# Eight-core hybrid decoder layer: first tile in five pieces, sums and softmax steps moved, activations scaled from the fold, tail in halves

## The chip, the cores and the metric

One Trainium2 chip, all 8 NeuronCores, one launch. Each core has TensorE (PE, matmuls), VectorE (DVE), ScalarE (ACT), GpSimd (POOL) and SyncE (SP, which issues most transfers). The metric is the device time in microseconds of the slowest core.

## The reference

One layer on 512 tokens of width 1024, all in float32:

```
h = x + 1/2 * SwiGLU_1(RMSNorm(x))                    # 1024 -> 2 x 2816 -> 1024
h = h + W_out [ Conv(n) || DiffAttention(n) ]         # n = RMSNorm(h), one W_in
h = h + MemoryCrossAttention(RMSNorm(h), RMSNorm(mem))  # 4 heads of 256, 256 memory tokens
h = h + 1/2 * SwiGLU_2(RMSNorm(h))
y = RMSNorm_final(h)
```

The attention takes the difference of two softmaxes per head (4 heads), causal, with rotary positions; the convolution is causal and depthwise, 31 wide. The inputs are drawn at random.

## The kernel before

**Cores.** The first FFN, the keys and the values are computed for all 512 tokens on every core; from the queries on each core handles its own 64 tokens (OWN), and there is no exchange between cores. x is held transposed, hT [128, 8 chunks, 512]: the 1024 channels are 8 chunks (DC) of 128 partitions.

**Weights.** They stream from HBM once per core as tiles of 1 MB ([128, 2048]), in the order of the list PLAN: gu1 and down1 tiles of the first FFN, conv_g 0, conv_a 0, q 0, conv_g 1, conv_a 1, q 1, k 0, k 1, v 0, v 1, then four tiles each of out, xq, xk, xv, xo, 22 tiles gu2 and 11 tiles down2. SP issues the loads in that order into 9 buffers, later 22, each waiting on w_used until its buffer is free.

**Split products.** For gu1, down1, k and v each operand is taken as a high and a low part: ScalarE writes w_hi (hi_part, L474), VectorE w_lo = w_raw - w_hi (low_part, L838), and a product is three matmuls (L1233 to L1235): hi x hi, lo x hi, hi x lo. ISSUED says at which tile's turn a later tile's parts are made: ISSUED[n] = [n + 2].

**Head.** Tiles 0 and 1 come in four pieces each (FIRST = 4), two chunks per piece, and x in four pieces between those of tile 0. For each piece ScalarE makes n_hi (L484) and w_hi (first_hi, L731), VectorE n_lo (L854) and w_lo (first_lo, L1196). PE runs 28 warm-up matmuls (WARM_UP, L1353) and then starts with chunk 0. Squares of x are made on ScalarE and added up on GpSimd (add_square, L781); the norm is multiplied in after the product. For this PE forms the column sums (token_sums, L1288), ScalarE the root (L500), VectorE the reciprocal and a diagonal (token_norm, sq, L861 and L865), PE spreads it (spread, L1294).

**After the first FFN** the same chain runs again: token_sums(1, 3) behind conv_g 1, spread(1, 3) behind conv_a 1, while VectorE still makes the low parts for k 0, k 1 and v 0 (L838).

**Products for 64 tokens** (own_product, L1240): two chunks share the array, so a result of 512 columns lies in two halves of 128 partitions. It is copied to SBUF (rows: ScalarE L509 for even units, VectorE L937 for odd ones) and turned and folded by PE against fold_1 (fold_rows, L1251 and L1252) into [128, 4 chunks, 64]. add_own (L944) adds it to h_own, own_gain (L952) multiplies by the gain of the next norm into op_b (for xq) or op_a (for gu2), the next products read that, and the norm itself (own_square L537, own_reduce, own_sums, own_root L541, own_inverse) is multiplied in later.

**Attention's end.** PE attends with 4 heads, sums the squares of the result for head pairs (head_sums, both pairs after the second product of out 0), ScalarE takes roots, VectorE o_normed (L850, L927) writes op_a chunks 4 to 7, read from the third out tile on.

**Memory attention.** After xk 3: x_scores(0), fold_query(2) and (3), x_turn(0), x_scores(1), mixing. In between VectorE takes the maximum (x_maximum, L981) and the inverse (x_fold, xfold, L988), ScalarE the exponential (x_exps, L555) behind a table load (L480).

**Tail.** The last unit (down2, 1) is copied by ScalarE in one piece, folded, added, squared, summed with the rest, and y (L1191) is stored in one transfer.

Of the kernel before, what the change touches and what calls it, by code (L numbers as in the profile page):

```python
# [22 lines left out]
ALU = mybir.AluOpType  # L23
# [69 lines left out]

MIXED_BANK = (4, 5, 6, 7, 0, 1, 2, 3)
# [17 lines left out]
WARM_UP = 28  # L112
FIRST = 4

PIECES = 2 * FIRST - 1
# [66 lines left out]
ISSUED = [[n + 2] if n + 2 < AT["conv_g", 0] else [] for n in range(N_TILES)]  # L182

# [12 lines left out]
def hybrid_layer(nc, xT, memT, mem, positions, columns, constants, weights, out):  # L196
    base = (nc.sbuf_base + 63) // 64 * 64

    with ExitStack() as ctx:
# [106 lines left out]
        w_first = [[sem(f"w_first{n}_{p}") for p in range(FIRST - 1)] for n in range(2)]  # L306
        w_hi_act, w_lo_dve, w_used = sem("w_hi_act"), sem("w_lo_dve"), sem("w_used")
        x_landed = [sem(f"x_landed{c}") for c in range(FIRST)]
# [7 lines left out]
        chunk_squared = sem("chunk_squared")  # L316
# [17 lines left out]
        o_sq_done, o_stat, o_std, o_scaled = map(sem, ("o_sq_done", "o_stat", "o_std", "o_scaled"))  # L334
        own_added, own_gained, own_sq, own_parts, own_stat, own_std = map(sem, (
# [11 lines left out]
        y_done = sem("y_done")  # L347
# [44 lines left out]
        def first_piece(p):  # L392

            return slice(p * TILE // FIRST, (p + 1) * TILE // FIRST)

        def piece_landed(n, p):

            return w_first[n][p] if p < FIRST - 1 else w_landed[n]

# [10 lines left out]
        def _(sp):  # L410
# [31 lines left out]
            def load_piece(n, p):  # L442
                cols = first_piece(p)
                sp.dma_start(w_raw[n][:, cols], weights[n][:, cols]).then_inc(piece_landed(n, p), 16)
# [7 lines left out]
            for p in range(FIRST):  # L452
# [12 lines left out]
            sp.wait_ge(y_done, 1)  # L465
            sp.dma_start(out.rearrange("(c p) t -> p c t", p=P), y[:, :, :]).then_inc(y_stored, 16)
            sp.wait_ge(y_stored, 16)

        @block.scalar
        def _(act):  # L470
# [107 lines left out]
            def ffn2_step(step, n):  # L578

                if step % 2 == 0:  # L580
                    half = step // 2
                    if 0 <= half - 1 < UNITS_2 and half % 2 == 1:
                        copy_rows("gu2", half - 1, n - 1)
# [6 lines left out]
            def after(kind, i, n):  # L590
# [48 lines left out]
                elif kind == "v" and i == 1:  # L639
# [21 lines left out]
                    o_square(0)  # L661
                    o_square(1)
                    o_root(0)
# [18 lines left out]
                elif kind == "xk":  # L682
                    if i == 0:
                        act.wait_ge(mem_spread, 1)
                        act.activation(mem_r[:, :], bank[:, 3, 0:M], ACT.Copy).then_inc(mem_r_copied, 1)
                    copy_rows("xk", 2 * i, n)
                    if i in (1, 2):
                        xk_copy(i - 1)
                    if i == 3:

                        load_table(ACT.Exp)
                        x_exps(0)
                        xk_copy(2)
# [24 lines left out]
                elif kind == "down2":  # L718
# [986 lines left out]
```

## Time and profile before

| | |
|---|---|
| median of 3 runs | 593.5 us (592.33 to 622.65) |
| profiled execution, time | 591.45 us |
| its span, slowest core (7) | 589.7 us |
| spans of the 8 cores | 587.0 to 589.7 us |
| PE busy | 575.6 us (98%) |
| VectorE, ScalarE, GpSimd busy | 269.6, 172.7, 115.3 us |
| read from HBM | 105.38 MB per core |

The profile is of one execution. Times in it count from the span's start. PE's matmuls overlap, and their ends are modelled. An engine's wait is given in brackets behind the instruction that waited, with what released it.

### The profile page before, as it was taken

Reading aid. Unit: us, or ns where it says so; the run is one execution under the profiler, and the core shown is the slowest. Engines: PE = TensorE matmul, PEld = TensorE weight load, DVE = VectorE, ACT = ScalarE, POOL = GpSimd, SP = SyncE. Lnnn points to the kernel's source line nnn. Section 1 sums busy time; section 2 is a strip of 40 time slices with the busy share of each in tenths; the row PEclk is TensorE's granted clock in tenths of the full one; section 3 lists DMA queues with packets and bytes.
Section 4 is the critical chain, followed back from the end, with each engine's and each line's share of the span. In section 5 each row is a group of like instructions: output and inputs, shape, how many; then the busy total and the mean of one; then the engine's idle time right before and its main releaser. Section 6 shows DMA issues by size and latency. Waiting matters only on the chain.

```text
span 589.7 us, 7645 instructions; the slowest of 8 cores (587.0 to 589.7 us)
## 1 busy us (share of the span) xinstructions
PE 575.6 (98%) x3290; PEld 425.9 (72%) x3290; DVE 269.6 (46%) x348; ACT 172.7 (29%) x236; POOL 115.3 (20%) x71
## 2 busy tenths in 40 slices
PE   8999999999999999999999999999999998999995
PEld 8777888888888888888888888647867357644442
DVE  2647665454353454344444534982942433132212
ACT  3734422232222312222213311761035323122120
POOL 1599997000000000000000000527800000000000
PEclk9999999999999999999999999999999999999999
DMA  7997132231231221322211312695469999999991
GB/s 195 329 321 260 72 144 71 78 137 71 83 131 72 103 111 71 123 92 73 71 72 71 143 71 81 226 303 183 140 215 342 323 342 345 347 334 326 334 345 46
DMA packets 18596, 106.14 MB, mean 180 GB/s; under 512 B 2817, under 2 KB 3969, under 8 KB 6658
## 3 DMA queue, kind: packets, MB, share of 16 engines
q1 hardware_dynamic: 18560, 105.65, 52.5%
q8 instruction: 26, 0.43, 0.3%
q14 instruction: 8, 0.07, 0.0%
q10 hardware_dynamic: 2, 0.00, 0.0%
HBM read 105.38 MB, written 0.26 MB: 179 GB/s over the span
## 4 chain that ended last, share of the span: by engine, by line
PE 88%; DVE 6%; DMA 2%; ACT 2%; issue 1%; SPq 0%; DVEq 0%; ACTq 0%
PE bank L1233 22%; PE bank L1235 22%; PE bank L1234 22%; PE bank L1240 15%; PE bank L1251 5%; DMA hT<-in_xT 2%; DVE n_lo L854 2%; DVE w_lo L838 2%; PE bank L1252 1%; PE bank L1298 1%; PE bank L1299 1%; DVE hT L1056 1%; PE bank L1294 0%; ACT w_hi L474 0%; DVE o_r L850 0%
## 5 line engine op out<-in xcount | busy, mean ns | idle before, releaser
L1233 PE MATMUL bank<-n_hi,w_hi 128*128 128x512 f32 x384 | 151.0, 393 | 2.7 <-DVE w_lo L1196 2.0
L1235 PE MATMUL bank<-n_hi,w_lo 128*128 128x512 f32 x384 | 149.5, 389 | 0.0
L1234 PE MATMUL bank<-n_lo,w_hi 128*128 128x512 f32 x384 | 149.5, 389 | 0.0
L838 DVE TENSOR_TENSOR w_lo<-w_raw,w_hi 128x2048 fp32r<-128x2048 f32 (+1 forms) x36 | 85.8, 2387 | 34.3 <-ACT w_hi L474 34.3
L474 ACT ACTIVATE w_hi<-w_raw 128x2048 fp32r<-128x2048 f32 (+1 forms) x36 | 66.7, 1858 | 70.8 <-PE bank L1235 68.1
L1233 PEld LDWEIGHTS bank<-n_hi,w_hi 128*128 128x128 f32 x384 | 72.1, 188 | 19.8 <-issue 2.1
L1235 PEld LDWEIGHTS bank<-n_hi,w_lo 128*128 128x128 f32 x384 | 72.1, 188 | 15.2
L1234 PEld LDWEIGHTS bank<-n_lo,w_hi 128*128 128x128 f32 x384 | 72.1, 188 | 15.0 <-issue 0.2
L1233 PE MATMUL bank<-h_hi,w_hi 128*128 128x512 f32 x176 | 68.5, 389 | 0.0
L1234 PE MATMUL bank<-h_lo,w_hi 128*128 128x512 f32 x176 | 68.5, 389 | 0.0
L1235 PE MATMUL bank<-h_hi,w_lo 128*128 128x512 f32 x176 | 68.5, 389 | 0.0
L1240 PE MATMUL bank<-w_raw,op_a 128*64 128x512 f32 x240 | 55.6, 593 | 0.8 <-DVE op_a L952 0.4
L778 POOL COPY ss<-gate 128x512 f32<-128x512 f32 x1 | 0.6, 611 | 268.8 <-ACT gate L494 268.8
L1033 DVE TENSOR_TENSOR up<-bank,r_bc 128x512 f32<-128x512 f32 x22 | 15.2, 689 | 74.5 <-PE bank L1235 74.5
L1056 DVE SCALAR_TENSOR_TENSOR hT<-bank,hT 128x512 f32<-128x512 f32 x48 | 31.9, 685 | 28.6 <-PE bank L1235 28.6
L602 ACT ACTIVATE h_hi<-hf 128x512 fp32r<-128x512 f32 x22 | 13.9, 632 | 93.5 <-DVE hf L1036 93.5
L1234 PEld LDWEIGHTS bank<-h_lo,w_hi 128*128 128x128 f32 x176 | 33.0, 188 | 6.9
L1235 PEld LDWEIGHTS bank<-h_hi,w_lo 128*128 128x128 f32 x176 | 33.0, 188 | 6.9
L1233 PEld LDWEIGHTS bank<-h_hi,w_hi 128*128 128x128 f32 x176 | 33.0, 188 | 6.8
L600 ACT ACTIVATE gate<-gate 128x512 f32<-128x512 f32 x22 | 13.9, 632 | 74.5 <-DVE gate L1031 74.5
L1240 PEld LDWEIGHTS bank<-w_raw,op_a 128*64 128x64 f32 x240 | 17.9, 137 | 23.9 <-issue 23.8
L830 POOL TENSOR_TENSOR taps_x<-u_win,par 128x992 f32<-128x992 f32 x8 | 24.7, 3126 | 17.6 <-ACT u_win L633 14.8
(214 smaller groups left out, 664.8 us busy)
## 6 DMA issues: line engine op xcount, KB each, us to landing
w_raw<-in_weights SPq DMA_DIRECT2D x93, 1024.0 KB, 14.7
hT<-in_xT SPq DMA_DIRECT2D x4, 512.0 KB, 9.5
w_raw<-in_weights SPq DMA_DIRECT2D x8, 256.0 KB, 11.8
memT_raw<-in_memT SPq DMA_DIRECT2D x1, 1024.0 KB, 24.7
w_raw<-in_weights SPq DMA_DIRECT2D x2, 512.0 KB, 3.8
mem_raw<-in_mem SPq DMA_DIRECT2D x1, 1024.0 KB, 10.7
const<-in_constants SPq DMA_DIRECT2D x1, 416.5 KB, 14.3
out_yT<-y SPq DMA_DIRECT2D x1, 256.0 KB, 2.6
```

What stands on the lines that cost most here:

```text
L474: act.activation(w_hi[HI_SLOT[n]][:, 0:w], w_raw[RAW_SLOT[n]][:, 0:w], ACT.Copy).then_inc(w_hi_act, 1)
L600: act.activation(gate[:, i % 2, :], gate[:, i % 2, :], ACT.Silu).then_inc(silu_done, 1)
L602: act.activation(h_hi[:, i % H_SLOTS, :], hf[:, i % 2, :], ACT.Copy).then_inc(h_hi_done, 1)
L830: pool.tensor_tensor(taps_x[m % len(taps_x)][:, :, :], windows, taps, ALU.mult).then_inc(taps_done, 1)
L838: dve.tensor_tensor(w_lo[s][:, 0:w], w_raw[s][:, 0:w], w_hi[HI_SLOT[n]][:, 0:w].bitcast(F32), ALU.subtract).then_inc(w_lo_dve, 1)
L1033: dve.tensor_tensor(up[:, b, :], bank[:, gu1_banks(i)[1], :], r_bc[:, :], ALU.mult).then_inc(up_scaled, 1)
L1056: dve.scalar_tensor_tensor(out=hT[:, c, :], in0=bank[:, 4 + j, :], scalar=0.5, in1=hT[:, c, :], op0=ALU.mult, op1=ALU.add).then_inc(hT_rea ...
L1233: pe.matmul(dst, w[0], x[0], start=first, stop=False)
L1234: pe.matmul(dst, w[0], x[1], start=False, stop=False)
L1235: return pe.matmul(dst, w[1], x[0], start=False, stop=last)
L1240: return pe.matmul(dst[half, :], x, w, start=c < 2, stop=c >= count - 2)
L1251: pe.matmul(dst[0:OWN, :], w[:, 0:OWN], x, start=start, stop=stop)
```

## The change

- **Head.** CUTS replaces FIRST: tile 0 and x come in five pieces (chunk 0, chunk 1, chunks 2-3, 4-5, 6-7), tile 1 in four as before. 22 warm-up matmuls instead of 28. The parts of tile 3 are made right after those of tile 2, at tile 0's turn (ISSUED). The last three squares are added up by VectorE (late_squares), and GpSimd adds them in one.
- **Behind FFN1.** token_sums(1, 3) moves from the end of conv_g 1 to the middle of conv_a 1, spread(1, 3) from the end of conv_a 1 to the start of k 0.
- **Head sums.** head_sums(0) directly behind the attention, head_sums(1) in out 0; out 2 waits for the first pair, and for the second after two products. ScalarE: o_root(0) ahead of o_square(1).
- **Activations.** own_gain_ahead makes h x gain during out and xo; own_gain_chunks adds fold x gain chunk by chunk from PSUM; add_own comes later. PE waits for each chunk (own_gained). The first gu2 tiles run in the order of GU2 (unit 0 and 1, first halves, then second halves).
- **Memory softmax.** The table load of Exp ahead of copy_rows, x_maximum(0) ahead of VectorE's copy_rows, xk_copy(2) ahead of x_exps(0).
- **Tail.** The last unit's copy, fold, addition, square, sum and store in two halves each, y in two transfers.

The diff, cut to its core:

```diff
+GU2 = [(0, 0), (1, 0), (0, 1), (1, 1)] + [divmod(i, 2) for i in range(4, FC)]
+LAST_FOLD = (5, 6)
-WARM_UP = 28
-FIRST = 4
-
-PIECES = 2 * FIRST - 1
+WARM_UP = 22
+
+CUTS = ((0, 1, 2, 4, 6, DC), (0, 2, 4, 6, DC))
+
+PIECES = len(CUTS[0]) + len(CUTS[1]) - 3
 ISSUED = [[n + 2] if n + 2 < AT["conv_g", 0] else [] for n in range(N_TILES)]
+ISSUED[0:2] = [[2, 3], []]
...
-            for p in range(FIRST):
-
-                sp.dma_start(hT[:, 2 * p:2 * p + 2, :], x_view[:, 2 * p:2 * p + 2, :]).then_inc(x_landed[p], 16)
+            for p in range(len(CUTS[0]) - 1):
+
+                c0, c1 = CUTS[0][p:p + 2]
+                sp.dma_start(hT[:, c0:c1, :], x_view[:, c0:c1, :]).then_inc(x_landed[p], 16)
                 load_piece(0, p)
...
-            sp.wait_ge(y_done, 1)
-            sp.dma_start(out.rearrange("(c p) t -> p c t", p=P), y[:, :, :]).then_inc(y_stored, 16)
-            sp.wait_ge(y_stored, 16)
+            y_view = out.rearrange("(c p) t -> p c t", p=P)
+            for b in range(2):
+                sp.wait_ge(y_done, b + 1)
+                sp.dma_start(y_view[:, 4 * b:4 * b + 4, :], y[:, 4 * b:4 * b + 4, :]).then_inc(y_stored, 16)
+            sp.wait_ge(y_stored, 32)
...
                     o_square(0)
+                    o_root(0)
                     o_square(1)
-                    o_root(0)
                     o_root(1)
...
+                    if i == 3:
+                        load_table(ACT.Exp)
                     copy_rows("xk", 2 * i, n)
                     if i in (1, 2):
                         xk_copy(i - 1)
                     if i == 3:
-
-                        load_table(ACT.Exp)
+                        xk_copy(2)
                         x_exps(0)
-                        xk_copy(2)
                         xk_copy(3)
...
-                        copy_rows("down2", 1, n)
-                        own_square(2, 1)
+
+                        act.wait_ge(w_used, n + 1)
+                        act.wait_ge(folded, UNIT["down2", 1] - 1)
+                        for t in range(2):
+                            cols = slice(2 * t * P, 2 * (t + 1) * P)
+                            act.activation(rows[:, 1, cols], bank[:, rows_bank(("down2", 1)), cols],
+                                           ACT.Copy).then_inc(last_rows, 1)
+                        for t in range(2):
+                            act.wait_ge(own_added, 6 + t)
+                            act.activation(squares[:, 4 + 2 * t:6 + 2 * t, :], h_own[:, 4 + 2 * t:6 + 2 * t, :],
+                                           ACT.Square).then_inc(own_sq, 1)
...
+                if phase == 0 and chunk >= DC - 3:
+                    if chunk == DC - 1:
+
+                        pool.wait_ge(late_squares, 2)
+                        pool.wait_ge(ss_done, DC - 3)
+                        pool.tensor_tensor(ss[:, :], ss[:, :], square_of(0, DC - 2), ALU.add).then_inc(ss_done, 3)
+                    return
...
+            def own_gain_ahead(phase):
+
                 if phase == 0:
                     dve.wait_ge(own_copied, 1)
+                else:
+                    dve.wait_ge(own_added, 2)
+                dve.tensor_tensor((op_b, op_a)[phase][:, :, :], h_own[:, :, :], gain((G_XATTN, G_FFN2)[phase], 0, DC),
+                                  ALU.mult).then_inc(gained_ahead, 1)
+
+            def own_gain_chunks(phase, b):
+
+                dst, g, unit = (op_b, op_a)[phase], (G_XATTN, G_FFN2)[phase], (("out", "xo")[phase], b)
+                dve.wait_ge(folded, UNIT[unit] + 1)
+                dve.wait_ge(gained_ahead, phase + 1)
+                for k in range(4):
+                    c = 4 * b + k
+                    dve.scalar_tensor_tensor(out=dst[:, c, :], in0=folded_out(unit)[:, k, :],
+                                             scalar=par[:, g + c:g + c + 1], in1=dst[:, c, :], op0=ALU.mult,
+                                             op1=ALU.add).then_inc(own_gained, 1)
...
                 elif kind == "out":
-                    if i == 3:
+                    if i == 0:
+                        own_gain_ahead(0)
+                    elif i == 3:
+                        own_gain_chunks(0, 0)
+                        copy_rows("out", 1, n)
                         add_own(0, 0, 1.0)
-                        copy_rows("out", 1, n)
                 elif kind == "xq":
                     if i == 0:
+                        own_gain_chunks(0, 1)
                         add_own(0, 1, 1.0)
...
+                    if i == 3:
+                        x_maximum(0)
                     copy_rows("xk", 2 * i + 1, n)
...
+                        for t in range(2):
+                            dve.wait_ge(last_folded, t + 1)
+                            c0, cols = 4 + 2 * t, slice(2 * t * OWN, 2 * (t + 1) * OWN)
+                            dve.scalar_tensor_tensor(out=h_own[:, c0:c0 + 2, :],
+                                                     in0=bank[:, LAST_FOLD[t], cols].rearrange("p (c q) -> p c q", c=2),
+                                                     scalar=0.5,
+                                                     in1=h_own[:, c0:c0 + 2, :], op0=ALU.mult,
+                                                     op1=ALU.add).then_inc(own_added, 1)
...
+                        for b in range(2):
+                            dve.tensor_tensor(y[:, 4 * b:4 * b + 4, :], gained[:, 4 * b:4 * b + 4, :], each(own_r[:, :], 4),
+                                              ALU.mult).then_inc(y_done, 1)
...
+            dve.wait_ge(chunk_squared, DC - 1)
+            late = square_of(0, DC - 2)
+            dve.tensor_tensor(late, late, square_of(0, DC - 1), ALU.add).then_inc(late_squares, 1)
+            dve.wait_ge(late_squares, 1)
+            dve.tensor_tensor(late, late, square_of(0, DC - 3), ALU.add).then_inc(late_squares, 1)
...
                     last_tokens(n, i, 1)
-                    if i:
-                        token_sums(1, 3)
                 elif kind == "conv_a":
-                    last_tokens(n, i, 2)
-                    if i:
+                    last_tokens(n, i, 2, (lambda: token_sums(1, 3)) if i else None)
+                elif kind == "k":
+                    if i == 0:
                         pe.wait_ge(const_landed, 16)
                         pe.wait_ge(col_std, 2)
                         spread(1, 3)
-                elif kind == "k":
...
                             attend(h)
+                        head_sums(0)
                 elif kind == "out":
                     if i == 0:
                         pe.wait_ge(u_silu, CC)
                     elif i == 2:
-                        pe.wait_ge(o_scaled, 2)
+                        pe.wait_ge(o_scaled, 1)
...
-                    if i < 2:
-                        pe.wait_ge(own_gained, 2 + i + 1)
...
+                    b, half = GU2[i]
+                    own_tile(n, ("gu2", b), half, op_a,
+                             (lambda: fold_rows("xo", 1)) if i == 0 else None, DC if i < 4 else None)
```

## Rows read from the trace of the kernel before

**Rows 1.** The page of the slowest core: busy time of each engine.
```profile
PE 575.6 (98%) x3290; PEld 425.9 (72%) x3290; DVE 269.6 (46%) x348; ACT 172.7 (29%) x236; POOL 115.3 (20%) x71
```
**Rows 2.** The view of the cores: span and mean granted clock.
```profile
core 5: 589.6 us, clock 0.994
core 7: 589.7 us, clock 0.998
```
**Rows 3.** Waits of PE, core 7: releaser; us in total, times, longest.
```profile
PE bank L1251 <- DVE xfold L988: 1.2, 1, 1.2
PE bank L1251 <- ACT rows L509: 1.1, 2, 0.7
PE bank L1251 <- ACT squares L537: 1.1, 1, 1.1
...
PE bank L1233 <- DVE w_lo L838: 0.7, 1, 0.7
PE bank L1294 <- DVE sq L865: 0.7, 1, 0.7
PE bank L1240 <- DVE op_a L952: 0.4, 2, 0.2
PE bank L1240 <- DVE op_a L927: 0.4, 1, 0.4
...
PE bank L1240 <- DVE op_b L952: 0.2, 1, 0.2
```
**Rows 4.** Waits of PE, core 5.
```profile
PE bank L1233 <- DVE w_lo L1196: 2.1, 1, 2.1
...
PE bank L1233 <- DVE w_lo L838: 0.2, 1, 0.2
```
**Rows 5.** Timeline of PE, core 7, first 40 us: start, duration, instruction, wait.
```profile
1.02 9.46 PE L1353 MATMUL bank<-ones 128*128 128x128 f32 x56 [1.02 <-POOL small L755]
...
10.79 0.39 PE L1235 MATMUL bank<-n_hi,w_lo 128*128 128x512 f32 x1
11.02 0.40 PE L1233 MATMUL bank<-n_hi,w_hi 128*128 128x512 f32 x1
...
13.90 0.47 PE L1233 MATMUL bank<-n_hi,w_hi 128*128 128x512 f32 x1 [0.66 <-DVE w_lo L1196]
...
18.22 0.47 PE L1233 MATMUL bank<-n_hi,w_hi 128*128 128x512 f32 x1 [1.33 <-DVE w_lo L1196]
...
38.57 1.02 PE L1294 MATMUL bank<-sq,ones 128*128 128x512 f32 x2
```
**Rows 6.** Timeline of ScalarE, core 7, first 20 us.
```profile
12.40 0.63 ACT L731 ACTIVATE w_hi<-w_raw 128x512 fp32r<-128x512 f32 x1 [2.01 <-DMA w_raw<-in_weights]
15.30 1.34 ACT L484 ACTIVATE n_hi<-hT,par 128x512 fp32r<-128x512 f32 x2 [2.27 <-DMA hT<-in_xT]
```
**Rows 7.** Stretches of core 5: busy us and instructions, clock, DMA share, GB/s.
```profile
12.00:13.00 1.00, 1.00 (x4) 0.81 (x3) 0.28 (x1) 1.00 (x2) 0.00 (x0) 0.50 1.06 410
```
**Rows 8.** Timeline of VectorE, core 7, low parts in two places.
```profile
31.11 3.21 DVE L838 TENSOR_TENSOR w_lo<-w_raw,w_hi 128x2048 fp32r<-128x2048 f32 x1
...
385.94 7.09 DVE L838 TENSOR_TENSOR w_lo<-w_raw,w_hi 128x2048 fp32r<-128x2048 f32 x3
```
**Rows 9.** Timeline of VectorE, core 7, the end.
```profile
585.95 0.69 DVE L1191 TENSOR_TENSOR y<-gained,own_r 128x512 f32<-128x512 f32 x1
```
**Rows 10.** Timeline of VectorE, core 7, behind the fold of out 0.
```profile
464.40 0.42 DVE L944 SCALAR_TENSOR_TENSOR h_own<-bank,h_own 128x256 f32<-128x256 f32 x1 [3.50 <-PE bank L1252]
```
**Rows 11.** Timeline of ScalarE, core 7, the memory softmax.
```profile
488.00 1.28 ACT L480 ACT_TABLE_LOAD   x1
```
**Rows 12.** Timeline of ScalarE, core 7, the last copy of rows.
```profile
581.77 0.60 ACT L509 ACTIVATE rows<-bank 128x512 f32<-128x512 f32 x1 [6.85 <-PE bank L1240]
```
**Rows 13.** Stretches of core 7, the end of the loads.
```profile
577.00:578.00 1.00, 1.00 (x8) 0.29 (x4) 0.00 (x0) 0.00 (x0) 0.00 (x0) 1.00 0.06 25
```
**Rows 14.** Stretches of core 7, the first loads.
```profile
9.00:10.00 1.00, 1.00 (x12) 1.00 (x11) 1.00 (x3) 0.95 (x3) 0.00 (x0) 1.00 0.84 80
```

More of the change, by code:

```diff
@@ L582, in ffn2_step @@
                     if 0 <= half - 1 < UNITS_2 and half % 2 == 1:
-                        copy_rows("gu2", half - 1, n - 1)
+                        copy_rows("gu2", half - 1, n - 1 if half > 1 else n)
                     if 0 <= half - 3 < UNITS_2:
@@ L736, in _ @@
             act.wait_ge(par_landed, 16)
-            for p in range(FIRST):
+            for p in range(len(CUTS[0]) - 1):
                 act.wait_ge(x_landed[p], 16)
-                for c in (2 * p, 2 * p + 1):
+                for c in chunks_of(0, p):
                     gained_hi(c, G_FFN1)
                 first_hi(0, p)
-            for p in range(FIRST):
+            for p in range(len(CUTS[1]) - 1):
                 first_hi(1, p)
-                for c in (2 * p, 2 * p + 1):
+                for c in chunks_of(1, p):
                     if c in SQUARED[0]:
@@ L951, in own_gain @@
                 dve.wait_ge(own_added, 2 * phase + b + 1)
-                dve.tensor_tensor((op_b, op_a, gained)[phase][:, c0:c0 + 4, :], h_own[:, c0:c0 + 4, :],
-                                  gain((G_XATTN, G_FFN2, G_FINAL)[phase], c0, 4), ALU.mult).then_inc(own_gained, 1)
+                dve.tensor_tensor(gained[:, c0:c0 + 4, :], h_own[:, c0:c0 + 4, :], gain(G_FINAL, c0, 4),
+                                  ALU.mult).then_inc(own_gained, 1)
             def own_reduce(phase, b):
@@ L1199, in _ @@
             dve.wait_ge(par_landed, 16)
-            for p in range(FIRST):
-                for c in (2 * p, 2 * p + 1):
+            for p in range(len(CUTS[0]) - 1):
+                for c in chunks_of(0, p):
                     gained_lo(c, G_FFN1, c + 1)
@@ L1322, in attend, with head_sums @@
                 last.then_inc(pv_done, 1)
-            def head_sums():
-                for p in range(2):
-                    pe.wait_ge(o_sq_done, p + 1)
-                    sum_over_partitions(bank[:, p, 0:P], [o_sq[:, p * P:(p + 1) * P]]).then_inc(o_stat, 1)
+            def head_sums(p):
+                pe.wait_ge(o_sq_done, p + 1)
+                sum_over_partitions(bank[:, p, 0:P], [o_sq[:, p * P:(p + 1) * P]]).then_inc(o_stat, 1)
             def own_sums(phase):
@@ L1595, in use @@
                     if i == FC // 2 - 1:
-                        fold_rows("down2", 1)
-                        pe.wait_ge(own_parts, 5)
-                        pe.wait_ge(own_sq, 6)
-                        sum_over_partitions(bank[:, 0, 0:OWN], [sq_parts[:, 0, :]] + [squares[:, c, :] for c in range(4, DC)]
-                                            ).then_inc(own_stat, 1)
+                        for t in range(2):
+                            pe.wait_ge(last_rows, t + 1)
+                            for c in (2 * t, 2 * t + 1):
+                                last = halved(bank[:, LAST_FOLD[t], c * OWN:(c + 1) * OWN],
+                                              rows[:, 1, c * P:(c + 1) * P], fold_1, True, True)
+                            last.then_inc(last_folded, 1)
+                        pe.wait_ge(own_parts, 5)
+                        halved(bank[:, 0, 0:OWN], ones, sq_parts[:, 0, :], True, False)
+                        for c in range(4, DC):
+                            if c % 2 == 0:
+                                pe.wait_ge(own_sq, 6 + (c - 4) // 2)
+                            last = halved(bank[:, 0, 0:OWN], ones, squares[:, c, :], False, c == DC - 1)
+                        last.then_inc(own_stat, 1)
             pe.wait_ge(consts_set, 2)
```

71 lines of the change are left out of this document (37 added, 34 removed).

## The prediction

> **What bounds the kernel now.** I read the page first: TensorE (PE) is busy 575.6 of 589.7 us [rows 1]. No other engine is near that, so the time is PE's own work plus its idle time, and a change that takes no matmul away can win only from some 14 us. Next the view of the cores: the slowest are cores 7 and 5 [rows 2], and the time is that of the slowest. Then the waits of PE on core 7 [rows 3] and two of core 5 [rows 4]. They are the list of everything that can be won; each entry is one place of the program. A wait costs 0.16 us more than its row says: pipelined matmuls start 0.23 us apart and show 0.39 us of duration [rows 5], so a matmul without a wait would have started 0.16 us before the modelled end of the last one. Last the start, the softmax and the end engine by engine. The profiled execution took 591.45 us: its span of 589.7 and 1.75 around it. The median of the runs shown is 593.5, 2.05 above it; the sum is made on the profiled one and carried over.
>
> **The first tile in five pieces, fewer warm-up matmuls.** Chunk 0 and chunk 1 of x and of the first tile come in transfers of their own, so the first product can start once chunk 0 is there. The 28 warm-up matmuls (56 records, 9.46 us from 1.02) become 22, which ends them near 8.5 instead of 10.5 [rows 5], and chunk 0 should be ready by then, since both single pieces are half of what landed before. But look at what ends PE's waits after it. Chunk 2 starts at 13.90 because ScalarE waited until 12.40 for the weights of chunks 2 and 3; chunk 4 starts at 18.22 because x's chunks 4 and 5 landed at 15.28 [rows 5, 6]. Ahead of both stand the same bytes in the new order, and their pieces are cut as before. So I take both gates where they are: PE starts 1.7 us earlier and waits 1.7 us longer, gain 0. From 18.22 on nothing of the first two tiles is waited for. The warm-up matmuls run ahead of a gate, so their removal is worth nothing either.
> The bounds: on core 5 PE waited 2.1 us for its first weights [rows 4] and then had a granted clock of 0.50, the 1.2 GHz level, for about 4 us [rows 7]: matmuls twice as far apart, 9 in the time of 17, some 1.9 us lost. In the new order the wait ahead of chunk 2 is 13.90 - 8.5 - 12 x 0.23 = 2.6 us on core 7. A fall there costs from 0 (it ends before 18.22) to 1.9 us (on a core where chunk 2's gate is the last). The other end is a gain of 1.9: core 5 starts its first products before its clock falls. Both are far from each other; I take 0, which is what the gates of core 7 say.
> The Trainium skill (TensorE: Matmul & The Clock Gate, Part 1) says that the array's clock is low by default and that activity releases it; the fall on core 5 agrees. By that rule the longer wait in front of chunk 2 is a risk, the second rival below.
>
> **The split of tile 3 moved ahead of the first tile's epilogue** (ISSUED). Tile 3's high and low parts are now made directly behind those of tile 2, ahead of everything that ScalarE and VectorE do after tile 0. That takes away PE's wait for w_lo of L838: 0.73 + 0.16 = 0.9 us on core 7 [rows 3], 0.2 + 0.16 = 0.35 on core 5 [rows 4]. What is queued behind it: on VectorE the diagonal with the norms, for which PE's spread waits. VectorE started tile 2's low part at 31.11 and took 3.21 us [rows 8]; a second one ends at 37.5, reciprocal and diagonal near 38.5, and PE came to the spread at 38.57 [rows 5]. So it costs 0 by 0.1 us; with a later landing of tile 3 it could cost 1. I take 0. The same edit's last squares are added by VectorE instead of GpSimd: two additions of 0.69 [rows 9] in VectorE's idle time ahead of 31.11, nothing on the path of core 7.
>
> **Sums behind FFN1.** PE waits 0.7 + 0.16 = 0.9 us for the diagonal (sq, L865) [rows 3]. Before it VectorE has three low parts, 7.09 us from 385.94 to 393.0 [rows 8], so what is late is its queue, not the sums; moving the column sums two products back (they then end near 390.5) costs nothing. The spread goes behind q 1 (four products of two matmuls, 1.9 us), which covers the wait: gain 0.9. Its readers on VectorE have the conv product ahead of them and lose nothing.
>
> **Head sums apart.** The sums of head pair 0 go right behind the attention, those of pair 1 stay in out 0, and the third out tile waits for one pair at a time. The wait for op_a (L927), 0.4 + 0.16 = 0.55, goes; the second sum may wait 0.15 for its square, since ScalarE now has a root ahead of it. Gain 0.4.
>
> **Activations scaled straight from the fold.** Before: fold, addition (0.42 us at 464.40 [rows 10]), gain, then PE. Now h x gain lies ready (made in VectorE's idle time), and four instructions of 64 columns each add fold x gain. 512 columns take 0.69 [rows 9] and 256 take 0.42 [rows 10], so an instruction is about 0.15 us and 0.00105 per column, 0.22 for 64 columns. The first chunk is there 0.2 us behind the fold instead of 0.85, and the next ones come faster than PE's products (0.46 us each, two matmuls). So the waits for op_b (0.2 + 0.16) and both for op_a at L952 (0.4 + 0.32) go [rows 3]; for the second one the order of the four first gu2 tiles helps, as the second half of the chunks is now read two tiles later. What pays: copy_rows("out", 1) and ("xo", 1) stand behind 0.9 us instead of 0.85, and PE comes 0.36 earlier, so it waits about 0.1 at each fold; the additions, squares and partial sums end some 0.4 later, covered by a tile. Gains 0.3 and 0.65. Bounds: if each small instruction takes as long as one of 256 columns (0.42), the copies are 0.8 late twice and the sums behind them 0.6 late twice.
> The Trainium skill (VectorE: DVE Perf Modes, section on the TRN2 errata) says that every SBUF-source instruction pays a fixed extra and that many small tiles pay it each: a rule against this edit, rival 3.
>
> **Memory softmax ahead of copies.** PE waits 1.2 + 0.16 = 1.4 us for xfold [rows 3]. The table load of Exp, 1.28 us from 488.00 [rows 11], stands in that chain, behind the copy of rows that itself waits for a fold. It moves ahead, where ScalarE waits for PE's scores, and the maximum goes ahead of VectorE's copy. The exponential could start at 488.0 + 1.28 at the earliest; now only xk_copy(2), some 0.2, stands behind 488.00: it starts 1.1 to 1.2 us earlier, and VectorE's small chain ends about 0.25 behind PE's last fold. Gain 1.15. The other wait there, for ScalarE's rows, stays (0.4 of the 1.1; the longest, 0.7, is the tail's).
>
> **The tail in halves.** Behind the last product: copy of rows from 581.77 (0.60) [rows 12], fold, addition, square (PE waits 1.1 us [rows 3]), sums, root, reciprocal, y (0.69 from 585.95 [rows 9]), store. In halves the second half of a stage runs beside the first half of the next: about 0.15 from the fold, 0.15 from the addition, 0.15 from square and sums, and 0.25 at y, whose second half ends as early as one of 0.69 but whose first half is already being stored. Gain 0.7; bounds 0.2 (each half costs its fixed part, two stores) and 1.0.
>
> **Sum.** Core 7: 0.9 + 0.9 + 0.4 + 0.3 + 0.65 + 1.15 + 0.7 = 5.0 us, to 584.7. Core 5: 0.55 less, 4.45, to 585.15, the slowest. So 589.7 - 585.15 = 4.55 us: 591.45 becomes 586.9, and on the basis of the median 593.5 becomes 588.9.
>
> **Rivals.**
> 1. *Weights become the end.* From 455 us on the edits bring PE 2.5 us forward while the loads run at their limit. On core 7 the loads drain in the stretch 577 to 578 [rows 13], and the last tile's first product is 8 x 0.23 = 1.9 us before 581.77 [rows 12], near 579.9. Slack 1.9 to 2.4 against 2.5: up to 0.6 us given back on this core; against it, other cores' loads end earlier. Time 589.5. Chance 0.12.
> 2. *The clock falls in the longer wait of the head*, as on core 5 [rows 7], on a core that becomes the slowest: + 1.9 less the 0.3 by which such cores lie lower now. 590.5. For: 2.6 us of waiting against the 2.1 that preceded the fall. Against: on core 7 most of it is over before 18.22. Chance 0.2.
> 3. *Small instructions cost their fixed part.* The 0.95 of the scaled activations turn into a loss of about 1: 590.8. Against: 0.42 for 256 columns leaves little fixed part. Chance 0.1.
> 4. *The head pays.* Pieces land earlier too and core 5's fall is gone, so the slowest core wins 1 to 2 more: 587.3. Chance 0.12.
> 5. *Slower than before.* The first weights come slowly: 80 GB/s for core 7 in the stretch from 9 to 10 [rows 14]. Two more transfers of half the size now stand ahead of x's chunks 4 and 5. If each of the two small weight pieces meets such a stretch of 3 us, chunk 4's piece lands up to 6 us later, and beyond 18.22 each microsecond is one of the span: 588.9 + 6 = 594.9. It decides from a slip of 4.6 us on. Chance 0.03.
> 6. *The moved waits only come back* elsewhere (the change does not do what it says in the middle): half of the sum, 591.2. Chance 0.05.
>
> **How the numbers follow.** The forecast, 588.9, has 0.38. The range reaches from rival 4's lower side to past rivals 2, 3 and 6, with a microsecond for the spread of the runs (592.3 and 593.5 before): 586.0 to 592.5. 2% is 11.9 us, about what a measurement of this kernel can tell from no change. All waits together are about 14 us, so faster by over 2% has 0.01; a slip of 12 us in the head 0.01; within 2% 0.98.
>
> **What would show it.** Right: PE's list of waits has no sq, no op_b, no op_a, no w_lo L838 left, xfold at 0.2 or less; chunks 2 and 4 still start near 14 and 18 on the slow cores, with a longer wait ahead of them. Wrong: a granted clock of 0.50 behind 12 us on several cores; waits for rows at the two fold places of over 0.3; a wait of the last down2 tiles for a transfer; chunk 4's start under 17 on all cores.

## The result and the profile after

The changed kernel takes **589.23 us** (median of 5 runs, 588.92 to 589.85) against 592.3 for the kernel before (median of the four that count, from 591.6). The ratio is 0.9941, 95% interval 0.9922 to 0.9959: 3.5 us less. The prediction said 588.9, made on a median of 593.5; its own sum was 4.55 us. In some executions of any kernel a die runs at a lower clock for its whole length; such executions and cores are left out of every number here. Where a second number helps, it is the mean span of all cores that are left, over all runs of a kernel: 589.1 (standard error 0.1) before, 585.7 (0.2) after.

The page of the slowest core, busy time of each engine, answers to [rows 1]:

```profile
PE 574.5 (98%) x3278; PEld 421.0 (72%) x3278; DVE 278.0 (47%) x367; ACT 173.6 (30%) x239; POOL 111.2 (19%) x69
```

The view of the cores, against [rows 2]:

```profile
core 5: 587.2 us, clock 0.995
...
core 7: 588.0 us, clock 0.999
```

The profiled execution took 589.85 us, its span 588.0: 1.7 us less than the span before, although the time as a median fell by 3.1. The profiled execution before was a short one (591.45 where the medians are 592.3 and 593.5), the one after the longest of its five. So the traces are compared place by place, and the size is taken from the runs.

The waits of PE on core 7 (releaser; us in total, times, longest), against [rows 3]:

```profile
PE bank L1309 <- DMA w_raw<-in_weights: 3.3, 4, 1.2
PE bank L1302 <- DVE w_lo L1260: 3.1, 2, 2.7
PE bank L1425 <- POOL small L776: 1.0, 1, 1.0
PE bank L1320 <- ACT rows L740: 0.5, 1, 0.5
PE bank L1320 <- ACT rows L521: 0.4, 1, 0.4
PE bank L1320 <- DVE v L950: 0.3, 1, 0.3
PE bank L1320 <- ACT squares L744: 0.3, 1, 0.3
```

xfold, sq, op_a (both), op_b and the w_lo of tile 3 are gone, and the wait for squares fell from 1.1 to 0.3: every wait that the edits aimed at. The first line is new. In the trace of the kernel before no core waits for a transfer of weights behind the head; now all eight cores do, 1.0 to 3.3 us in total, 2.2 on average.

PE's timeline at both ends of core 7 (start, duration, instruction, wait) says where:

```profile
1.02 7.90 PE L1425 MATMUL bank<-ones 128*128 128x128 f32 x44 [1.02 <-POOL small L776]
8.68 0.47 PE L1302 MATMUL bank<-n_hi,w_hi 128*128 128x512 f32 x1
...
14.43 0.47 PE L1302 MATMUL bank<-n_hi,w_hi 128*128 128x512 f32 x1 [2.75 <-DVE w_lo L1260]
...
570.69 1.94 PE L1309 MATMUL bank<-w_raw,hid 128*64 128x512 f32 x8 [0.52 <-DMA w_raw<-in_weights]
573.83 1.94 PE L1309 MATMUL bank<-w_raw,hid 128*64 128x512 f32 x8 [1.20 <-DMA w_raw<-in_weights]
576.78 1.94 PE L1309 MATMUL bank<-w_raw,hid 128*64 128x512 f32 x8 [1.02 <-DMA w_raw<-in_weights]
579.26 1.94 PE L1309 MATMUL bank<-w_raw,hid 128*64 128x512 f32 x8 [0.54 <-DMA w_raw<-in_weights]
```

Now the lead: the start of the same PE instruction in both traces of core 7.

| place | before | after | lead | gained since the row above | forecast |
|---|---|---|---|---|---|
| spread of the head | 38.57 | 38.40 | 0.17 | 0.17 | 0 |
| turn of q behind FFN1 | 409.81 | 407.73 | 2.08 | 1.91 | 1.8 |
| first xq tile | 465.43 | 462.37 | 3.06 | 0.98 | 0.7 |
| own_sums(0) | 469.35 | 466.43 | 2.92 | -0.14 | |
| x_turn(0) | 490.53 | 486.42 | 4.11 | 1.19 | 1.15 |
| xv | 502.19 | 498.18 | 4.01 | -0.10 | |
| own_sums(1) | 522.34 | 517.64 | 4.70 | 0.69 | 0.65 |
| first down2 product | 561.10 | 556.43 | 4.67 | -0.03 | |
| last tile's first product | 579.84 | 579.26 | 0.58 | **-4.09** | 0 |
| end of the span | 589.7 | 588.0 | 1.7 | 1.1 | 0.7 |

The edits won 4.67 + 1.1 = 5.8 us on this core, more than the 5.0 of the sum, and the last tiles gave 4.1 back. The rows of the waits account for 3.3 + 4 x 0.16 = 3.9 of it.

The stretches of core 7 (busy us and instructions of PE, PEld, DVE, ACT, POOL, clock, DMA share, GB/s), first before:

```profile
430.00:440.00 10.00, 10.00 (x57) 5.45 (x56) 3.94 (x15) 3.47 (x7) 0.00 (x0) 1.00 0.54 167
440.00:570.00 130.00, 126.91 (x1252) 72.16 (x1252) 37.66 (x92) 37.79 (x82) 0.00 (x0) 1.00 1.00 335
570.00:575.00 5.00, 5.00 (x38) 1.98 (x36) 1.16 (x3) 0.42 (x1) 0.00 (x0) 1.00 0.98 360
575.00:580.00 5.00, 5.00 (x26) 1.72 (x24) 0.90 (x2) 0.00 (x0) 0.00 (x0) 1.00 0.18 75
```

then after:

```profile
430.00:440.00 10.00, 10.00 (x56) 5.47 (x56) 4.88 (x19) 4.61 (x9) 0.00 (x0) 1.00 0.87 246
440.00:570.00 130.00, 129.14 (x1278) 69.32 (x1277) 40.11 (x102) 36.94 (x81) 0.00 (x0) 1.00 1.00 333
570.00:575.00 5.00, 3.29 (x16) 0.97 (x16) 0.93 (x2) 0.23 (x1) 0.00 (x0) 1.00 0.90 300
575.00:580.00 5.00, 3.44 (x16) 0.83 (x14) 0.00 (x0) 0.00 (x0) 0.00 (x0) 1.00 0.07 29
```

The DMA engines are full (share 1.00) for 130 us in both, so in that stretch the loads can't speed up when PE does. Both kernels move 47.4 MB in these 150 us (sum of length times rate). The stream starts earlier (246 for 167 GB/s is 0.8 MB, 2.4 us of streaming) and then runs a trifle slower. What ends it is the last stretch: 29 GB/s at a share of 0.07, where one engine of 16 is 0.06.

That the stream starts earlier and ends no earlier is no accident of core 7. Counted from the packets of 8 KB in the traces, on average of the eight cores, the point from which 44 tiles were still to land was reached at 433.6 before and 431.9 after, the last packet ended at 576.0 before and 577.4 after (576.4 in a second execution of the changed kernel). So the last 44 tiles took 142.4 us before and 145.4 and 144.2 after. PE started on the last tile 1.8 to 3.6 us behind its last packet before, and 0.3 to 0.4 behind it after, on every core: before, each core had slack; now each one is released by its last packet.

The DMA view of that stretch, cut into 40 slices, shows it better:

```profile
DMA  3141101010010100101001010100100000000000
GB/s 131 66 197 66 66 0 66 0 66 0 0 66 0 66 0 0 66 0 66 0 0 66 0 66 0 66 0 0 66 0 0 0 0 0 0 0 0 0 0 0
```

Single packets of 8 KB, one every 0.3 us, the last of them over at 578.9. The last three tiles become whole 2.5 to 3.0 us apart (PE starts on them at 573.83, 576.78 and 579.26). The trace records 16 landings for a tile, one for each part of it. Of each of the last five tiles 15 parts landed within 2.5 us on this core and the sixteenth 3.0 to 3.8 us behind them, about the time of a tile in the full stream (3.1 at 333 GB/s). That looks like one engine that lags and brings the rest alone. It is at its worst here: on the other seven cores the last part of the last tile came 0.1 to 1.1 us behind the one before it, and their PE waited all the same. [rows 13] has the same thin end (0.06, 25 GB/s), but nobody waited for it: PE came later.

### The profile page after: what moved, and what is told of

Same layout as the page of the kernel before. It is cut to its first block, busy times and chain, and to the rows that moved or that the text cites. A ratio compares the mean times of both kernels' runs of the same rounds, so it can differ in the third digit from the quotient of the medians.

```text
span 588.0 us, 7649 instructions; the slowest of 8 cores (584.4 to 588.0 us)
## 1 busy us (share of the span) xinstructions
PE 574.5 (98%) x3278; PEld 421.0 (72%) x3278; DVE 278.0 (47%) x367; ACT 173.6 (30%) x239; POOL 111.2 (19%) x69
## 4 chain that ended last, share of the span: by engine, by line
PE 89%; DMA 8%; SPq 1%; DVE 0%; ACT 0%; issue 0%; DVEq 0%; ACTq 0%
PE bank L1302 22%; PE bank L1304 22%; PE bank L1303 22%; PE bank L1309 11%; DMA w_raw<-in_weights 8%; PE bank L1320 5%; PE bank L1348 2%; PE bank L1321 1%; SPq L453 1%; PE bank L1371 1%; PE bank L1372 1%; SPq L460 0%; PE bank L1367 0%; PE bank L1361 0%; PE bank L1474 0%
## 5 line engine op out<-in xcount | busy, mean ns | idle before, releaser
L1302 PE MATMUL bank<-n_hi,w_hi 128*128 128x512 f32 x384 | 151.3, 394 | 3.1 <-DVE w_lo L1260 3.1
L614 ACT ACTIVATE h_hi<-hf 128x512 fp32r<-128x512 f32 x22 | 13.9, 632 | 94.5 <-DVE hf L1080 94.5
L612 ACT ACTIVATE gate<-gate 128x512 f32<-128x512 f32 x22 | 13.9, 632 | 74.2 <-DVE gate L1075 74.2
L1309 PEld LDWEIGHTS bank<-w_raw,op_a 128*64 128x64 f32 x240 | 16.0, 137 | 24.0 <-issue 23.6
L858 POOL TENSOR_TENSOR taps_x<-u_win,par 128x992 f32<-128x992 f32 x8 | 24.7, 3124 | 16.7 <-ACT u_win L645 13.9
```

What stands on the lines that cost most here:

```text
L612: act.activation(gate[:, i % 2, :], gate[:, i % 2, :], ACT.Silu).then_inc(silu_done, 1)
L614: act.activation(h_hi[:, i % H_SLOTS, :], hf[:, i % 2, :], ACT.Copy).then_inc(h_hi_done, 1)
L858: pool.tensor_tensor(taps_x[m % len(taps_x)][:, :, :], windows, taps, ALU.mult).then_inc(taps_done, 1)
L1302: pe.matmul(dst, w[0], x[0], start=first, stop=False)
L1309: return pe.matmul(dst[half, :], x, w, start=c < 2, stop=c >= count - 2)
```

## The experiments

Times are medians of the executions that count. The kernels were timed in three groups, each on one chip; a (2) or (3) names the second and third. The ratio is to the kernel before in the same group.

| kernel | executions | time | ratio, interval | mean span of cores |
|---|---|---|---|---|
| middle edits undone | 5 | 589.1 | 0.9942, 0.9925 to 0.9960 | 585.9 |
| six gu2 tiles load half | 4 | 586.1 | 0.9898, 0.9862 to 0.9933 | 583.3 |
| both of these | 3 | 590.1 | 0.9952, 0.9932 to 0.9971 | 585.9 |
| last tile in four transfers | 4 | 589.9 | 0.9947, 0.9928 to 0.9967 | 585.0 |
| changed kernel again (2) | 2 | 589.7 | none of before counts | 585.1 |
| four pieces, 28 warm-ups (2) | 5 | 589.0 | | 585.3 |
| order of ISSUED as before (2) | 4 | 590.0 | | 585.8 |
| sums behind FFN1 as before (2) | 2 | 589.8 | | 585.8 |
| last three tiles in four (3) | 4 | 591.6 | 0.9977, 0.9933 to 1.0022 | 586.4 |
| 30 warm-ups (3) | 9 | 590.0 | 0.9953, 0.9917 to 0.9988 | 585.8 |
| both of these (3) | 10 | 591.2 | 0.9975, 0.9946 to 1.0004 | 586.9 |
| tail as before (3) | 5 | 590.0 | 0.9956, 0.9929 to 0.9983 | 586.1 |

**Is the given-back time the loads' doing?** First the changed kernel without its middle edits: head sums, scaled activations and memory softmax as before (the diffs from here on are cut to their core).

```diff
-                            attend(h)
-                        head_sums(0)
+                            attend(h)
...
-                        own_gain_chunks(0, 0)
-                        copy_rows("out", 1, n)
-                        add_own(0, 0, 1.0)
+                        add_own(0, 0, 1.0)
+                        copy_rows("out", 1, n)
...
-                    if i == 3:
-                        load_table(ACT.Exp)
                     copy_rows("xk", 2 * i, n)
```

> The changed kernel without its middle edits (head sums, scaled activations with the gu2 order, memory softmax as before). Theory A, the loads end the kernel: those edits only brought TensorE 2.6 us forward to wait for weights, so nothing is lost: 589.2 to 589.7 us (ratio to before 0.994), the waits for w_raw on core 7 fall from 3.9 to about 1.3 us. Rival B, each stage counts in full and the waits for weights are a property of this execution: 2.6 us slower than the changed kernel, 591.8.

589.1, no slower than the changed kernel, as theory A had it, and no core waits for weights any more (1.3 us had been expected to stay on core 7). PE's waits on its slowest core:

```profile
PE bank L1276 <- DVE w_lo L1234: 3.0, 2, 2.6
PE bank L1294 <- DVE xfold L1015: 1.2, 1, 1.2
PE bank L1399 <- POOL small L775: 1.0, 1, 1.0
PE bank L1294 <- ACT rows L739: 0.5, 1, 0.5
PE bank L1283 <- DVE op_a L979: 0.4, 2, 0.2
```

The wait of 1.2 for xfold is back and nothing comes of it: it stands where the 3.3 for weights stood. Edits that won 2.9 us of lead on core 7 (0.98 + 1.19 + 0.69) are worth nothing to the time.

Then the stream made shorter. In this kernel and the next, six gu2 tiles load only their first half, so the products of their second halves run on what lies in the buffer: 3 MB less, 9 us of streaming, PE's work unchanged.

```diff
-                sp.dma_start(w_raw[s][:, 0:width(n)], weights[n][:, 0:width(n)]).then_inc(w_landed[s], 16)
+                w = width(n) // 2 if PLAN[n][0] == "gu2" and 14 <= PLAN[n][1] < 20 else width(n)
+                sp.dma_start(w_raw[s][:, 0:w], weights[n][:, 0:w]).then_inc(w_landed[s], 16)
```

> The changed kernel, but the six tiles gu2 14 to 19 load only their first half (3 MB less; the other half of their products reads what the buffer held before). Theory A: the stream ends some 9 us earlier, no wait for w_raw is left, each core gets its 1.3 to 3.9 us back, the slowest ends near 584.4: 586.0 us. Rival B (the waits are not for bytes, but for the issue order or a fixed latency): 589.2, the last tile still waits about 0.5 us on each core.

586.1, 3.1 below the changed kernel (2.5 by the ratios, 2.4 in the mean span). The loads are over ahead of 570 and PE never stops; stretches of its slowest core:

```profile
565.00:570.00 5.00, 5.00 (x40) 1.81 (x36) 1.12 (x2) 0.20 (x1) 0.00 (x0) 1.00 0.52 198
570.00:575.00 5.00, 5.00 (x26) 1.66 (x24) 0.94 (x2) 0.42 (x1) 0.00 (x0) 1.00 0.01 3
```

**And are the middle edits worth their sum when the loads are out of the way?** The two edits together:

> Middle edits undone and the same 3 MB left out. Theory A: with the stream out of the way the middle edits are worth their full 2.6 us, so this one is 2.6 us slower than the light one: 588.6. Rival C (the middle edits are worth less than the leads read from the trace): less than 1.5 us slower.

590.1, 4.0 above the kernel with the short stream alone, where 2.6 was expected (mean span 2.6 more). With full loads the same edits made no difference, with short ones they do.

The traces say it more sharply than the times, if PE's way is cut in three at the instructions of the table of leads: from the spread of the head to the turn of q, from there to the first down2 product, from there to the end of the span. Mean of the cores that count, in us:

| kernel | spread to q | q to down2 | down2 to end |
|---|---|---|---|
| before | 371.1 | 151.3 | 28.7 |
| changed | 369.3 | 148.9 | 30.2 |
| changed, second execution | 369.2 | 148.8 | 29.5 |
| middle edits undone | 369.3 | 151.3 | 27.5 |
| six gu2 tiles load half | 369.2 | 148.7 | 27.5 |
| both of these | 369.2 | 151.3 | 27.5 |
| order of ISSUED as before | 369.7 | 148.7 | 28.9 |
| sums behind FFN1 as before (4 cores) | 370.2 | 148.7 | 29.5 |
| tail as before | 369.2 | 148.7 | 30.0 |

The early moves are worth 1.8, the middle edits 2.6, the tail 1.2 (28.7 to 27.5 where nothing waits for weights), and of these 5.6 us the loads take 2.7 and 2.0 back in the two executions of the changed kernel. In the three kernels that wait for no weights what lies behind the spread is the same on all eight cores within 0.3 us, so there the head alone decides which core is slowest. That is also where the 4.0 comes from: in the profiled executions the slowest core of the kernel with both edits came to its spread at 40.3, that of the kernel with the short stream at 38.7, which is 1.6 on top of the 2.6.

**Can the end be had back by smaller transfers?** First the last down2 tile in four transfers, each product waiting for its own quarter.

```diff
+                if n in w_last:
+                    for k in range(4):
+                        cols = slice(k * 4 * P, (k + 1) * 4 * P)
+                        sp.dma_start(w_raw[s][:, cols], weights[n][:, cols]).then_inc(w_last[n][k], 16)
+                    return
...
+                        if n in w_last:
+                            pe.wait_ge(w_last[n][k], 16)
```

> The changed kernel with the last down2 tile loaded in four pieces, TensorE waiting for each. Theory A: behind the last byte only one product of 0.46 us stands instead of four of 1.86, so 1.4 us faster than the changed kernel where the last tile is waited for: 587.9. Rival D (smaller transfers and three more issues make the stream later): no gain, 589.2 or more.

A miss: 589.9 where 587.9 was expected. The last tile's own wait went, but on its slowest core those for the three tiles ahead of it stayed (0.4, 1.3 and 0.6 us). (Its mean span, 585.0, is the lowest of the kernels with full loads, so a small gain is not excluded.) So the last three tiles:

> The changed kernel with its last three down2 tiles loaded in four transfers each; a product waits only for its own quarter. Theory A (the stream of weights sets the end, and PE waits for whole tiles although most of each has landed): the wait of 1.3 us ahead of the last tile but one goes too, PE ends about 1 us behind the last quarter's landing instead of 2 to 3, 0.7 to 1.3 us less than the changed kernel (589.2): 588.2. Theory B (the end is set by the drain of the stream and by the head of the slowest core; smaller transfers only move the waits around, as with the last tile alone): 589.2 within 0.4.

591.6, and by the ratios (0.9977 for 0.9941) 2 us slower than the changed kernel, though the intervals overlap, where 0.7 to 1.3 were to be won. Theory A fell. What can be read comes from the kernel that had 30 warm-ups as well. Stretches of its core 7:

```profile
570.00:575.00 5.00, 5.00 (x36) 1.80 (x34) 1.49 (x4) 0.42 (x1) 0.00 (x0) 1.00 0.99 255
575.00:580.00 5.00, 4.14 (x12) 1.15 (x12) 0.00 (x0) 0.00 (x0) 0.00 (x0) 1.00 0.81 277
```

The wait of PE fell from 3.3 to 0.8 there and the thin stream is gone, but the last packet ends later: at 578.7 on average of the eight cores, for 577.4 and 576.4 in the two executions of the changed kernel. A quarter's rows are 2 KB long instead of 8. In the first stretch they moved 255 GB/s at a share of 0.99, in the second 277 at 0.81, so one stretch proves nothing. Over all packets of the eight cores one of 2 KB took 0.111 us on average, 0.44 for 8 KB, and one of 8 KB took 0.393: 13% longer for the same bytes. On 3 MB, 9 us of streaming, that is 1.2 us, an estimate that fits what was lost; no run separates it from the greater number of transfers.

**The head.** Does its new cut do anything? Four pieces and 28 warm-up matmuls again, all else changed:

```diff
-CUTS = ((0, 1, 2, 4, 6, DC), (0, 2, 4, 6, DC))
+CUTS = ((0, 2, 4, 6, DC), (0, 2, 4, 6, DC))
-WARM_UP = 22
+WARM_UP = 28
```

> The changed kernel with tile 0 in four pieces and 28 warm-up matmuls as before; all else kept. Theory A, the gates of chunks 2 and 4 set the head and the fifth piece only lengthens a wait: no difference, 589.2. Rival E, the longer wait and the smaller transfers cost: the spread near 38 us came 0.55 us later in the mean of the cores in the changed kernel (38.12 against 37.57), so this one is 0.5 us faster, 588.7, with fewer cores whose clock falls behind 12 us.

589.0 against 589.7, the mean span of the cores 585.3 against 585.1: the five pieces win nothing that can be measured.

The clock of the head differs from core to core. In the changed kernel cores 5 and 6 had a granted clock of 0.50 (the 1.2 GHz level) from 12 to 14 us, here core 5:

```profile
12.00:14.00 2.00, 2.00 (x5) 1.54 (x6) 0.80 (x2) 1.56 (x3) 0.00 (x0) 0.50 1.05 401
14.00:16.00 2.00, 1.12 (x5) 0.59 (x4) 1.98 (x4) 1.82 (x4) 0.00 (x0) 0.96 1.06 400
```

PE had waited 2.3 us for its first weights there, so this is not the fall ahead of chunk 2 that the prediction feared. Cores 2 and 7 waited 2.7 us ahead of chunk 2 and kept 1.00. More warm-up matmuls shorten that wait:

```diff
-WARM_UP = 22
+WARM_UP = 30
```

> The changed kernel with 30 warm-up matmuls instead of 22: they end near 11 instead of 8.9 us, and the pause ahead of chunk 2 (14.4) shrinks from over 2 us to some 0.6. Theory A (the clock falls because of that pause): no core shows 0.50 between 12 and 18 us any more; the cores that had it gain up to 1.9 us at their spread, 0.3 to 0.8 of it in the time of the slowest core: 588.7. Theory B (the pause was hidden, the gates of chunks 2 and 4 or the loads set the end anyway): 589.2 within 0.4. Theory C (the warm-up now stands ahead of chunk 0 on early cores): up to 1 us slower, 590.

590.0, ratio 0.9953 against 0.9941: no gain, theory B or C. Of eight cores one still fell, core 2, behind a wait of 1.9 us, and it was the slowest (590.6 against 582.7 to 586.7):

```profile
14.00:16.00 2.00, 1.43 (x5) 1.20 (x6) 1.25 (x3) 1.58 (x3) 0.00 (x0) 0.82 1.05 406
16.00:18.00 2.00, 2.00 (x6) 1.51 (x6) 1.98 (x4) 1.82 (x4) 0.00 (x0) 0.50 1.04 303
```

Both mends together, meant to beat the changed kernel, don't:

> Both edits together: the last three tiles in four transfers and 30 warm-up matmuls. If each of the two theories A holds, their gains add: 587.6. If only the loads at the end count: 588.2. If neither: 589.2 within 0.4.

591.2. Here cores 1, 4 and 7 fell to between 0.51 and 0.62 behind waits of 1.8 to 2.1 us, and these are its three slowest (588.4, 589.1, 589.4, the others 583.1 to 587.0).

Taken over the twelve traces in which all cores count, the clock fell on 28 of 64 cores in the eight executions with 22 warm-up matmuls, and on 6 of 32 in the four with 28 or 30; the spread stood at 38.1 on average in the first, at 37.7 in the second. So the new head seems to cost some 0.4 us, near what so few executions can tell.

**The early moves one by one.** The order of ISSUED as before:

```diff
-ISSUED[0:2] = [[2, 3], []]
```

> The changed kernel with tile 3's parts made at tile 1's turn as before. Theory A: this place lies ahead of the stream of loads that ends the kernel, loads and products move together, so the wait for w_lo is back and its 0.35 to 0.9 us count in full: 589.9. Rival F, everything that TensorE gains is given back at the end: 589.2.

590.0 against 589.7; the mean span rises by 0.7. The wait for the low part is back, 0.2 us on every core, and the way from the spread to q is 0.5 longer. The span beyond that is not this edit's: in the profiled execution five cores fell to a clock of 0.50 and the spread came at 38.8, for 38.0 in the changed kernel of the same group. The sums behind FFN1 as before:

```diff
-                    last_tokens(n, i, 2, (lambda: token_sums(1, 3)) if i else None)
+                    last_tokens(n, i, 2)
```

with the sums at the end of conv_g 1 and the spread at the end of conv_a 1.

> The changed kernel with the sums behind FFN1 where they were. Theory A: ahead of the stream as well, the wait for the diagonal of 0.9 us is back and counts in full: 590.1. Rival F: 589.2.

589.8, mean span 0.7 more. The wait for the diagonal is back, 0.7 us on every core, and spread to q is 1.0 longer. What the two edits are worth on PE is clear from the traces; what of it reaches the time is not: both differences of the times are near what the runs can tell, and neither theory A nor rival F is excluded.

**The tail.** In one piece again:

```diff
-                        for t in range(2):
-                            cols = slice(2 * t * P, 2 * (t + 1) * P)
-                            act.activation(rows[:, 1, cols], bank[:, rows_bank(("down2", 1)), cols],
-                                           ACT.Copy).then_inc(last_rows, 1)
+                        copy_rows("down2", 1, n)
+                        own_square(2, 1)
```

> The changed kernel with the end of the kernel before: copy, addition, square, y and store of the last unit in one piece each. Theory A (the tail lies behind everything, loads too, so nothing can give it back): slower than the changed kernel by the 0.9 to 1.0 us read from the two traces, 590.1; PE waits once for the squares, 1.1 us. Theory B (halves cost as much as they hide): 589.2 within 0.3.

590.0, ratio 0.9956 against 0.9941: 0.9 us more, as expected, though the intervals overlap, so the times alone don't show it. Its trace does. ScalarE and VectorE on its slowest core:

```profile
579.88 0.60 ACT L519 ACTIVATE rows<-bank 128x512 f32<-128x512 f32 x1 [10.31 <-PE bank L1289]
```

```profile
584.06 0.69 DVE L1235 TENSOR_TENSOR y<-gained,own_r 128x512 f32<-128x512 f32 x1
```

and the same two places of the changed kernel:

```profile
581.24 0.66 ACT L740 ACTIVATE rows<-bank 128x256 f32<-128x256 f32 x2 [11.01 <-PE bank L1309]
```

```profile
584.57 0.76 DVE L1254 TENSOR_TENSOR y<-gained,own_r 128x256 f32<-128x256 f32 x2
```

From the copy to y 4.18 us in one piece, 3.33 in halves; from the copy to the end of the span (587.8, 588.0) 7.9 and 6.8.

## Why the prediction was right, and where not

**The time** was within 0.4 us, and by the ratio the change won 3.5 us for the 4.55 of the sum. Every wait went as listed, but three errors met in it, and the 0.4 us are luck. The parts were reckoned too small in sum, what is given back far too small, and the sum was set on a median of 593.5 where the one it is compared with is 592.3: from 592.3 it would have said 587.8.

- *The bound.* PE and its waits: right for the kernel before. It doesn't hold for the changed kernel, where every core's last tile is released by its load.
- *The head at 0.* Right on core 7 (0.17 of lead), a little too good on the average of the cores, whose spread came at 38.1 for 37.6. The gates held only in part: chunk 2 started at 14.43 behind a wait of 2.75 (forecast 13.9 and 2.6), but chunk 4 had no wait on core 7.
- *ISSUED and FFN1*, 1.8: 1.9 together on core 7, 1.8 on average. Undone one at a time they are 0.5 and 1.0, so 0.3 of it has no edit to its name.
- *Head sums and scaled activations*, 0.7 and 0.65: 0.98 and 0.69. Four instructions of 64 columns took 0.86 us, 0.215 each, for the 0.22 worked out from [rows 9, 10]. **Rival 3**, the fixed part of small instructions, is refuted for this size. The fixed extra that the Trainium skill (VectorE: DVE Perf Modes, section on the TRN2 errata) puts on each is no more here than those 0.15 us of the estimate.
- *Memory softmax*, 1.15: 1.19. The table load ran at 479.26, in ScalarE's idle time.
- *The tail*, 0.7: 1.1 of span, past the bound of 1.0. From the copy to y 0.85 was won where 0.45 had been counted (fold, addition, square and sums), from y to the end of the span the 0.25 that had been counted.
- *Rival 1*, weights become the end, was the mechanism, with a price of at most 0.6 us and a chance of 0.12. It cost 4.1 on core 7. **The step that failed** is "from 455 us on the edits bring PE 2.5 us forward while the loads run at their limit", with its slack of 1.9 to 2.4. Two terms were mis-sized. All 4.67 us of lead count, not the 2.5 won behind 455: the sum let the loads end earlier by what was won ahead of them. They did start earlier (2.4 us of streaming on core 7), but the last packet came 0.9 us later. And the slack was smaller: PE starts on a tile some 0.4 us after its last packet (578.9, 579.26), so before it was 579.84 - 578.0 - 0.4 = 1.4, and 0.9 of that went because the last packet now came at 578.9 instead of 578.0. Some 0.5 was left (4.67 - 4.09).
- *Rival 2*, the clock: it fell on cores 5 and 6, not on core 7, and neither was the slowest. (The "about 4 us" of core 5's fall are not in [rows 7], which is a stretch of 1 us; the trace has 0.50 from 12 to 14 and 0.64 from 14 to 16.) Its test, "0.50 behind 12 us on several cores", came true, its price of 1.6 us did not show: such cores reached 587.2 and 587.1. But the risk is real: in nine of the twelve traces the slowest core is one whose clock fell in the head, and 22 warm-up matmuls saw more such cores than 28 or 30. That the profiled execution was spared is in part luck.
- *Rival 4*: no gain of the head. *Rival 5*: no head slipped by anything near the 4.6 us that it needed; the largest slip was core 1's, 35.88 to 38.06. *Rival 6*: the waits did not come back in the middle; they came back at the end, as rival 1.

**What stays open.** Why the stream takes longer when it starts earlier: by 3.0 and 1.8 us for the last 44 tiles in the two executions of the changed kernel, and by 1.7 with the middle edits undone. Whether it is one and the same DMA engine that lags on core 7, since the landings do not name it. No kernel was tried that keeps rows of 8 KB and spreads the last tiles otherwise.

## What to carry to other kernels

Ahead of summing waits, look for a resource whose share is 1.00 from somewhere to the end: from there on it can't follow another engine that comes earlier. Don't count on its end moving with its start either; here it did not, and all lead won on PE ahead of the last transfer was capped by the slack there. Read that slack core by core from the last tile's landing and not from the bulk, since a thin stream (here one sixteenth of the DMA share) can carry the last tiles. An edit behind the last transfer, as the tail is here, keeps its worth when those ahead of it lose theirs. And where the time is that of the slowest core, compare stretches between two instructions in the trace: they showed gains of 1.2 and 2.6 us clearly where the times were near their noise.

## What the runs showed of the hardware

- With eight cores streaming 1 MB tiles, a core gets 329 to 336 GB/s at a DMA share of 0.99 to 1.00, and that held for 130 us (kernel before and changed kernel).
- The end of a core's stream can be ragged: 29 GB/s at a share of 0.07 for the last stretch of core 7, the sixteenth part of each of the last five tiles 3.0 to 3.8 us behind the other fifteen; on the other cores 0.1 to 1.1 us for the last tile.
- Packets of 2 KB took 0.111 us on average and packets of 8 KB 0.393 under the full stream (last three tiles in four transfers, 30 warm-ups), 0.084 and 0.309 in the median.
- The clock fell to 0.50 behind waits of 1.8 to 2.3 us on some cores and stayed at 1.00 behind 2.7 us on others (changed kernel, 30 warm-ups, both mends).
